# Unread matmuls of ones in TensorE's gaps at the start of layer 0

### Which function is being tuned?

```python
def trunk(x, cond, ret_states, layers, final_norm, rows):
    for i in range(DEPTH):
        p = layers[i]
        sh1, sc1, g1, sh2, sc2, g2 = adaln(cond, p["w_mod"], p["b_mod"])   # silu(cond) @ w_mod + b_mod
        hmod = rms_norm(x, p["norm1"]) * (1.0 + sc1) + sh1
        if i % 2 == 0:
            mix, s_new = even_mixer(hmod, ...)    # proj = h @ w_in, split into q, k, v, g, u, z
        else:
            mix = odd_mixer(hmod, ...)
        x = x + g1 * mix
        hmod = rms_norm(x, p["norm2"]) * (1.0 + sc2) + sh2
        x = x + g2 * channel_mlp(hmod, p["ffn_w1"], p["ffn_w2"])
    return rms_norm(x, final_norm), new_states
```

### What was edited?

A helper `keep_warm(b, n)` claims PSUM bank `b` and issues `n` matmuls of a 128x128 tile of ones with 512 columns of ones (a 128-column tile read four times) into it. No engine reads the result, and nothing is signalled. It is called ahead of both modulation vectors and ahead of the q matmuls in each half: 6, 4 and 20 in the first half, 10, 16 and 5 in the second, 61 in all. The order of the other work is as before.

```diff
+        def keep_warm(b, n):
+
+            claim(b)
+            for i in range(n):
+                pe.matmul(PS[b][:, :], ones_bf[:, :], ones_bf[:, :].unsqueeze(1).broadcast_to([128, 4, 128]), start=True, stop=True)
+
 
         for half in range(2):
-            for i, which in enumerate((1, 0)):
-                modulation(0, which, half, 6 + i)
+            keep_warm((5, 7)[half], (6, 10)[half])
+            modulation(0, 1, half, 6)
+            keep_warm((5, 7)[half], (4, 16)[half])
+            modulation(0, 0, half, 7)
+            keep_warm((5, 6)[half], (20, 5)[half])
             if half == 0:
                 for b in range(6):
                     claim(b)
```

### What does the profiler show before the change?

How to read it: one execution, slowest core, us unless ns; L and a number is a source line. 1 busy time by engine, 2 the same in 40 slices (tenths; PEclk the granted TensorE clock), 3 DMA queues, 4 the chain that set the end, 5 groups by cost and what they waited for, 6 DMA issues and landing times.

```text
span 690.5 us, 12355 instructions; the slowest of 8 cores (686.9 to 690.5 us)
## 1 busy us (share of the span) xinstructions
PE 634.1 (92%) x4306; PEld 379.5 (55%) x4306; DVE 366.5 (53%) x816; ACT 300.9 (44%) x515; POOL 44.3 (6%) x87
## 2 busy tenths in 40 slices
PE   0458999879899999999999999999999999999995
PEld 0125645446556656656655656666656656444584
DVE  0373545474374547666998214666567666411134
ACT  0846745437442468777311213111268777510111
POOL 1000000100000000000100000000000000000000
PEclk9998999999999999999999999999999999999998
DMA  8999995652679999597699999899674658550013
GB/s 221 154 170 212 227 197 100 103 91 84 121 122 159 168 168 171 109 166 133 100 157 170 171 169 170 154 166 168 118 145 86 122 93 153 91 94 0 1 47 138
DMA packets 17931, 93.03 MB, mean 135 GB/s; under 512 B 2384, under 2 KB 5840, under 8 KB 8144
## 3 DMA queue, kind: packets, MB, share of 16 engines
q0 software_dynamic: 11088, 78.78, 68.2%
q1 hardware_dynamic: 6784, 13.48, 6.2%
HBM read 165.78 MB, written 5.24 MB: 248 GB/s over the span
## 4 chain that ended last, share of the span: by engine, by line
PE 87%; DMA 7%; DVE 2%; ACT 2%; issue 2%; SPq 0%; DVEq 0%; POOL 0%; ACTq 0%; POOLq 0%
PE ps L669 53%; PE ps L357 18%; PE ps L872 12%; DMA ring<-l_w_mod 5%; DMA xT<-xin 2%; PE ps L428 1%; ACT sqo L986 1%; DVE xT L1574 0%; PE ps L375 0%; PE ps L542 0%; PE ps L798 0%; PE ps L797 0%; PE ps L510 0%; PE ps L512 0%; PE ps L794 0%
## 5 line engine op out<-in xcount | busy, mean ns | idle before, releaser
L669 PE MATMUL ps<-hT,ring 128*128 128x512 bf16 (+1 forms) x1408 | 232.8, 326 | 0.3 <-DVE wbias L1521 0.3
L669 PEld LDWEIGHTS ps<-hT,ring 128*128 128x128 bf16 x1408 | 137.4, 98 | 88.7 <-issue 0.5
L1523 DVE TENSOR_TENSOR tq<-ps,rstd 128x256 f32<-128x256 f32 (+1 forms) x160 | 87.7, 555 | 67.0 <-ACT aT L1157 34.1
L1154 ACT ACTIVATE rl<-tq,wbias 128x256 f32<-128x256 f32 (+1 forms) x128 | 76.3, 606 | 27.1 <-DVE tq L1523 25.9
L872 PE MATMUL ps<-aT,ring 128*128 128x512 bf16 (+1 forms) x512 | 83.9, 326 | 1.1 <-DVE tq L1523 1.1
L669 PE MATMUL ps<-aT,ring 128*128 128x512 bf16 (+1 forms) x512 | 84.2, 326 | 0.0
L1224 DVE SCALAR_TENSOR_TENSOR prod<-ring,scB 128x1024 bf16<-128x1024 bf16 x64 | 76.1, 1218 | 0.0
L872 PEld LDWEIGHTS ps<-aT,ring 128*128 128x128 bf16 x512 | 50.0, 98 | 34.9 <-issue 1.6
L1142 ACT ACTIVATE hT<-xT,Amod 128x256 bf16<-128x256 f32 (+1 forms) x48 | 26.8, 605 | 95.2 <-DVE xT L1486 95.2
L669 PEld LDWEIGHTS ps<-aT,ring 128*128 128x128 bf16 x512 | 50.0, 98 | 32.3
L1157 ACT ACTIVATE aT<-rl 128x768 bf16<-128x768 f32 x64 | 54.0, 843 | 5.9
(11 more groups left out here) (141 smaller groups left out, 645.3 us busy)
## 6 DMA issues: line engine op xcount, KB each, us to landing
ring<-l_ffn_w POOLq DMA_DIRECT2D x32, 1024.0 KB, 15.1
ring<-l_w_mod POOLq DMA_DIRECT2D x24, 1024.0 KB, 16.4
ring<-l_w_in POOLq DMA_DIRECT2D x14, 1024.0 KB, 20.4
xT<-xin SPq DMA_DIRECT2D x4, 768.0 KB, 11.4
xo<-xoth SPq DMA_DIRECT2D x3, 1024.0 KB, 23.9
ring<-l_w_out POOLq DMA_DIRECT2D x4, 768.0 KB, 12.7
ns<-Sfp SPq DMA_DIRECT2D x8, 256.0 KB, 2.2
ring<-l_w_out POOLq DMA_DIRECT2D x2, 1024.0 KB, 14.1
```

Source lines behind the costliest of these rows:

```text
L669: inst = pe.matmul(PS[b][:, 0:width], w[:, k, m * 128:(m + 1) * 128], rhs(k), start=(first and k == ks[0]), stop=(last and k == ks[-1]))
L1154: act.activation(rl[:, m % 2, a:b_], tq[m % 3][:, a:b_], AF.Relu, bias=wbias[2 * l][:, m, c:c + 1]).then_inc(*ac.up("relu", l, m, gi))
L1523: dve.tensor_tensor(out[:, a:b_], PS[b][:, 0:b_ - a], rstd[:, a:b_], OP.mult).then_inc(*ve.up(*sig, gi))
```

### What were the times without the change?

| | |
|---|---|
| median of 3 runs | 690.53 us |
| the profiled execution's time | 691.62 us |
| its span (slowest core, core 1) | 690.5 us |
| spans of the 8 cores | 686.9 to 690.5 us |
| mean granted TensorE clock, core 1 | 0.987 |
| PE busy, share of the span | 634.1 us, 92% |
| DVE / ACT / POOL busy | 366.5 / 300.9 / 44.3 us |
| chain that ended last | PE 87%, DMA 7%, DVE 2%, ACT 2%, issue 2% |

### What did the forecast say?

Transfers were taken to bound the path up to 51 us, TensorE almost wholly the rest. Gain 2.2 us in q, less 0.2 for the modulation and 0.1 for the other tokens' load: 1.9 us, so 688.6 us, range 687.7 to 690.2.

### Did it help?

New time over old: 0.9985, so close to no change.

| | before | after |
|---|---|---|
| median of 22 runs | 690.85 us | 689.49 us |
| ratio, with its 95% interval | | 0.9985 (0.9978 to 0.9992) |
| the profiled execution's time | 691.62 us | 689.33 us |
| its span (slowest core) | 690.5 us (core 1) | 688.3 us (core 5) |
| spans of the 8 cores | 686.9 to 690.5 us | 685.0 to 688.3 us |

The ratio is a gain of 0.15%, or 1.0 us (0.6 to 1.5 us); the two medians are 1.4 us apart. The same kernel, timed once more on another chip beside the kernel before, took 687.88 against 690.05 us, a ratio of 0.9966 (0.9952 to 0.9979). Ratios and means leave out a few executions, of most of the kernels, in which one die ran at a clearly lower clock (up to 810 us).

The account below looks back on a forecast made before the run.

Parts of the forecast that it names:

- the transfers bound the start: Up to 51 us the chain runs through transfers, last the modulation weights at 51.33 us; earlier slow matmuls (5.6 us) cost nothing.
- the main term, 2.2 us: Second half of q, from 54.12 us: seven slow pairs go from 0.64 to 0.33 us each, 2.2 us less.
- k could start at once behind q: End of q near 59.4 us: the k weights have landed at 59.13 us, so k starts without a wait.
- a second piece of weights, v: Downstream of k: the second v piece has landed at 87.25 us and would be needed near 88.
- lateness at the fifth piece: Last modulation: the 16 fillers ahead of it should end between 50.8 and 52.0 us; charged 0.2 us.
- the other tokens' load: Load used from 77.3 us: may hold some tenths back; charged 0.1 us.
- The way to the other side: Clock stays low through 46 fillers (9.7 us more), last modulation 2 us late, ending near 692.5 us; chance of slower 0.07.
- about as late as forecast: First half of q: 20 fillers partly at low clock start q about 1 us late; its faster half gives that back.

### Why was the prediction right in direction and its gain too large?

The prediction was 688.6 us, 1.9 us under before; measured were 689.49 us and a gain of 1.0 us (0.6 to 1.5 us) by the ratio. In the trace, 1.6 us of gain can be seen. The prediction gave 0.72 to a gain of over 0.2% and 0.21 to less than that either way; the measured 0.15% (0.08 to 0.22%) is in the band that it held for less likely, and the repeat's 0.34% in the other.

**Main cause, shown.** The kernel became faster because TensorE runs the 16 pairs of q's second half, which stand right behind the last piece of modulation weights, at 2.4 GHz from their first pair: 4.98 us on each of the 8 cores, where they took 6.94 us in the median (6.76 to 7.86). Behind 3.55 and 1.56 us of idle time the clock had fallen to its lower level: the first seven pairs stepped by 0.64 us, the later ones by 0.33, and the granted clock of the two 5 us windows was 0.67 and 0.65 where it is now 1.00. With only the first half's 30 fillers the second half of q took 6.89 us and the kernel was no faster (ratio 0.9997, 0.9984 to 1.0010).

**Right: that the transfers bound the start.** The prediction said that nothing before the landing of the fifth weight piece, the last of the modulation weights, near 51 us, could count. The kernel with the first half's fillers alone shows it: the last matmul of q's first half started at 43.7 us instead of 45.5 (medians of 8 cores), TensorE then stood idle for 4.90 us on core 0, and no time was won.

**Right: the main term, 2.2 us,** for seven slow pairs that become fast. It was worked out on the slowest core, where the half went from 7.11 to 4.98 us, 2.1 us less; in the median over the cores it is 2.0 us.

**Wrong: that k could start at once behind q.** The prediction looked at k's weights and not at ScalarE, which has to copy q out of PSUM before k may write there. Between its second half of `hT` and that copy ScalarE does eight exponentials of 3.28 us. Before, it had been through with them 1.57 us ahead of q; 2.1 us off q used that up, and 0.44 us came back as a wait (q to k 1.18 us for 0.73). It is shown: with the exponentials moved into ScalarE's earlier idle time the step is 0.73 us again, and the same move without fillers changes nothing (ratio 1.0006). Of k's weights it was right: after, k waited for ScalarE on every core, and on the slowest one the weights had landed by 60.87 us at the latest, when k started at 61.13. The prediction gave a second piece of weights, v, as landed at 87.25 us. Its row shows only that it had landed by then, since TensorE and not the landing released it; neither profiled core shows TensorE waiting for it.

**Right in size: lateness at the fifth piece,** charged at 0.2 us. The last modulation started 0.06 to 0.83 us after the landing, where before it was 0.17; on some cores fillers were still running when the piece landed. The mean over the cores is 0.25 us, so 0.1 us more. With 57 fillers in place of 61 it vanished.

**The sum** of the trace is then 2.1 us off q in the mean over the cores, less 0.4 to ScalarE and 0.1 for the later modulation: 1.6 us, which is also what the medians from the fifth piece's landing to the first k matmul give (10.39 - 8.79 us). The term that the prediction put at nothing is ScalarE's 0.44 us; that it charged 0.1 us too much for the modulation and 0.1 us for the other tokens' load made up part of it, by chance. This last term isn't seen: on both profiled cores k's start and the other tokens' first products are 24.89 us apart.

**Open: the rest, between 1.6 and the measured 1.0.** A repeat of the same kernel on another chip gave 2.3 us (1.4 to 3.3), so the trace's 1.6 lies between the two measurements, just outside the first interval and inside the second. That fillers hold the transfers up by as much as that isn't borne out: the fifth piece landed at 51.2 us in one profile and 49.9 in the repeat (50.7 before); some tenths would not be seen. Two things that the change does not touch move the time by more than the difference. The landing varies by 2 us and more over the cores of one run. And from k to the end a core takes about 625.6 or about 627.2 us, by the clock between 130 and 150 us (see the last section); the slower kind were six of the eight cores in the profile before and four in the one after. In this pair of profiles the mean span fell by 1.6 us: 1.6 off landing to k, 0.6 back by a later landing, and 0.5 off the way from k to the end.

**The way to the other side** (the clock stays low through the fillers, 692.5 us) did not come. The 20 early ones did run mostly at the low clock (7.29 us on the slowest core, where 20 at 0.216 us are 4.3) and q started at 39.5 instead of 38.2 us in the medians, about as late as forecast; its own faster first half gave that back.

### What carries over to other kernels?

A clock that falls in a wait costs something only where TensorE sets the path right behind it. Find the last wait on a transfer, and fill the gap just ahead of it; work ahead of an earlier wait buys idle time. Then ask who takes the faster engine's output: an engine with 1.6 us of slack behind a stage that gets 2.1 us faster becomes the next wait, and moving its side work into its own idle time is the other half of the change. Size fillers by the spread of the landing, not by one trace, for both errors cost: too many held up the real work by up to 0.8 us, and with 10 cut to 6 the clock fell on one core, where the half of q took 6.66 us for 4.98.

### What did the runs show of the hardware that was not expected?

**A short gap can be enough, and its length does not decide.** With 14 fillers ahead of the last modulation and none before them, gaps of 0.70, 0.84 and 1.18 us kept the clock on three cores, and gaps of 0.81, 1.26, 1.81, 2.00 and 2.43 us lost it on the others (on the one with 1.26 us the granted clock fell to 0.55). Cores 3 and 4 of that profile: the first had slow pairs (6.66 us for the half), the second had none.

```profile
51.28 0.94 PE L357 MATMUL ps<-scT,ring 128*128 128x2 bf16 x32 [0.81 <-DMA ring<-l_w_mod]
```

```profile
49.68 0.94 PE L357 MATMUL ps<-scT,ring 128*128 128x2 bf16 x32 [1.18 <-DMA ring<-l_w_mod]
```

With 57 fillers, 6 and 16 of them ahead of the last two modulations, seven cores kept it, one of them behind a gap of 1.20 us, and one lost it behind gaps of 0.58 and 0.43 us. What decides which core is hit was not found out.

**The granted clock's column can be wrong early on.** In the kernel before, the window from 40 to 45 us says 1.00, while the q pairs in it start 0.64 us apart, the step of the low clock (0.33 at the high one). The Trainium skill, page "TensorE: Matmul & The Clock Gate", section "Seeing it yourself", warns that the recorded clock events have been observed to be unreliable, and this trace agrees. The steps between matmuls are the better witness.

**A later fall of the clock goes with two kinds of tail.** Two cores of the profile after, from 130 to 150 us, core 0 and then core 3:

```profile
130.00:150.00 20.00, 14.68 (x78) 6.68 (x76) 14.60 (x33) 6.48 (x10) 2.76 (x5) 0.91 0.70 113
```

```profile
130.00:150.00 20.00, 14.36 (x86) 6.91 (x85) 14.85 (x33) 7.58 (x12) 3.05 (x6) 1.00 0.70 112
```

From k to the end core 0, with a granted clock of 0.91, takes 626.9 us and core 3, with 1.00, takes 625.9 us. The 64 cores of the eight profiles part in the same way: the 24 with 1.00 in this window take 625.4 to 626.3 us, and the 40 below (0.91 to 0.93, one 0.83) take 626.9 to 628.5 us, the one 630.1. So about 1.6 us a core stand open there, as much as this whole change gave in the trace. What brings the clock down in this stretch was not looked into, and nothing was tried.
